# The matrix memory's masked exponents move from VectorE to POOL, and its bias into ScalarE's exponentials

### What does this kernel compute?

```python
d = jnp.where(causal, b[..., :, None] - b[..., None, :] + ig[..., None, :], -jnp.inf)
inter = b + m[..., None]
m_t = jnp.maximum(inter, d.max(-1))
s = jnp.einsum('bthd,bshd->bhts', qc, kc) * jnp.exp(d - m_t[..., None])
num = jnp.einsum('bhts,bshe->bhte', s, vc) + ...
h = num / jnp.maximum(jnp.abs(den), jnp.exp(-m_t))[..., None]
```

### What does the change do?

POOL adds the row maxima, broadcast over two tiles, to the two mask tiles in one instruction of 128x512. ACT then takes one exponential per tile, with the column term as its bias. DVE's two instructions per step (128x256 each) go. POOL's queue now holds, for each step, the DMA's issue and the add of the step before; its first add waits for a semaphore that DVE sends after the attention.

```diff
+            def masked_max(l, n):
+
+                sq, x, d = lsteps(l)[n]
+                ns = len(STILES[sq])
+                pool.wait_ge(sig(f"lmax{n % 2}"), 128 * l + 16 * (n // 2 + 1))
+                if n >= 2:
+                    weighted(pool, l, n - 2)
+                pool.tensor_tensor(lw[n % 2][:, ns - 2:ns, :], lmax[:, n % 2, :].unsqueeze(1).broadcast_to([P, 2, T]),
+                                   lmask[:, d, :, :], ALU.add).then_inc(sig("lw"), 1)
...
                         pool.wait_ge(sig("lexp"), 16 * l + n - 1)
                     pool.dma_start(lmax[:, n % 2, :], mrow_out[l, x, d, sq * T:(sq + 1) * T].partition_broadcast(P)
                                    ).then_inc(sig(f"lmax{n % 2}"), 16)
+                    if n == 0:
+                        pool.wait_ge(sig("lmask"), 16 * (l + 1))
+                        pool.wait_ge(sig("pairs_done"), l + 1)
+                    else:
+                        masked_max(l, n - 1)
+                masked_max(l, len(lsteps(l)) - 1)
...
                     L.wait("lw", 16 * l + n + 1)
-                    own = lw[n % 2][:, ns - 2:ns, :]
-                    for i in range(ns - 2):
-                        L.go(act.activation(lw[n % 2][:, i, :], lmax[:, n % 2, :], ACT.Exp,
-                                            bias=lc[:, STILES[sq][i], 0, d, x:x + 1], scale=-1.0))
-                    L.send(act.activation(own, own, ACT.Exp, scale=-1.0), "lexp")
+                    for i in range(ns):
+                        w = lw[n % 2][:, i, :]
+                        ins = act.activation(w, lmax[:, n % 2, :] if i < ns - 2 else w, ACT.Exp,
+                                             bias=lc[:, STILES[sq][i], 0, d, x:x + 1], scale=-1.0)
+                        if i < ns - 1:
+                            L.go(ins)
+                        else:
+                            L.send(ins, "lexp")
...
-                S(dve.memset(stat[:, 0:20], 1.0))
+                L.tell(dve.memset(stat[:, 0:20], 1.0), "pairs_done")
...
-                def exponents(n):
-
-                    sq, x, d = steps[n]
-                    ns = len(STILES[sq])
-                    L.wait(f"lmax{n % 2}", 128 * l + 16 * (n // 2 + 1))
-                    if n >= 2:
-                        weighted(dve, l, n - 2)
-                    for i in range(2):
-                        a = ns - 2 + i
-                        ins = STT(out=lw[n % 2][:, a, :], in0=lmax[:, n % 2, :], scalar=lc[:, STILES[sq][a], 0, d, x:x + 1],
-                                  in1=lmask[:, d, i, :], op0=ALU.subtract, op1=ALU.max)
-                        if i == 0:
-                            L.go(ins)
-                        else:
-                            L.send(ins, "lw")
...
-                exponents(0)
                 for n in range(len(steps)):
-                    if n + 1 < len(steps):
-                        exponents(n + 1)
                     weights(n)
```

More of the change, by code:

```diff
@@ L2803, in _ @@
                 attend_pairs(l)
-                S(dve.memset(stat[:, 0:20], 1.0))
+                L.tell(dve.memset(stat[:, 0:20], 1.0), "pairs_done")
                 L.wait("lem_ready", l + 1)
-                L.wait("lmask", 16 * (l + 1))
                 lc = temp[:, 672:736].rearrange("p (t w d h) -> p t w d h", t=4, w=2, d=2)
```

### Where does the old version spend its time?

The page is one execution under the profiler, slowest core; times in us unless marked ns, Lnnn a source line. Parts: engine busy times, 40 slices in busy tenths (PEclk is TensorE's granted clock), DMA queues, the critical chain, the costliest instruction groups (busy, mean ns, idle before and its releaser), DMA issues.

```text
span 2448.9 us, 34871 instructions
## 1 busy us (share of the span) xinstructions
PE 2367.0 (97%) x13346; PEld 1985.7 (81%) x13370; DVE 1681.2 (69%) x1943; ACT 1235.3 (50%) x1473; POOL 442.5 (18%) x377
## 2 busy tenths in 40 slices
PE   9999999999999998799999999889999999999998
PEld 7669998869998865678888888578888888888887
DVE  6556774466764667567645357758888888888887
ACT  5454344544333446332221134547777777777775
POOL 0003541004520000011002510003222221221222
PEclk9999999999998999799999999999999999999999
DMA  6574554414552311135555323028989989989995
GB/s 234 209 262 163 176 189 143 154 59 164 179 200 82 121 65 24 42 112 198 197 198 197 139 88 129 18 89 327 369 337 359 373 330 363 367 336 372 352 360 202
DMA packets 73252, 506.75 MB, mean 207 GB/s; under 512 B 8696, under 2 KB 9336, under 8 KB 13440
## 3 DMA queue, kind: packets, MB, share of 16 engines
q1 hardware_dynamic: 70704, 496.68, 55.2%
q0 software_dynamic: 2384, 7.84, 1.2%
HBM read 503.41 MB, written 1.08 MB: 206 GB/s over the span
## 4 chain that ended last, share of the span: by engine, by line
PE 89%; DVE 5%; ACT 3%; issue 2%; DMA 1%; POOL 0%; DVEq 0%; ACTq 0%; POOLq 0%
PE ps L479 85%; PE ps L544 1%; PE ps L1269 1%; DVE ring_r L2250 1%; DMA areaB<-mrow_out 1%; PE ps L800 1%; DVE temp L2588 1%; DVE h L2224 1%; ACT ring_hi L1582 0%; DVE temp L2315 0%; PE ps L649 0%; DVE h_r L2218 0%; ACT h L1631 0%; DVE h L2837 0%; ACT temp L2049 0%
## 5 line engine op out<-in xcount | busy, mean ns | idle before, releaser
L1582 ACT ACTIVATE ring_hi<-ring 128x2048 fp32r<-128x2048 f32 (+1 forms) x429 | 807.4, 1883 | 548.3 <-PE ps L479 330.4
L3023 DVE TENSOR_TENSOR ring_r<-ring,ring_hi 128x2048 fp32r<-128x2048 f32 x264 | 614.5, 2337 | 108.7 <-ACT ring_hi L1582 105.4
L2250 DVE TENSOR_TENSOR ring_r<-ring,ring_hi 128x2048 fp32r<-128x2048 f32 (+2 forms) x165 | 379.7, 2306 | 171.6 <-ACT ring_hi L1582 158.1
L479 PE MATMUL ps<-extra_r,ring_hi 128*128 128x256 f32 (+1 forms) x1432 | 459.7, 321 | 2.0 <-POOL h_r L1456 1.5
L479 PE MATMUL ps<-extra_r,ring_r 128*128 128x256 f32 (+1 forms) x1432 | 456.8, 319 | 0.0
L479 PE MATMUL ps<-h_r,ring_hi 128*128 128x256 f32 (+2 forms) x1400 | 444.5, 317 | 0.0
L479 PE MATMUL ps<-ring_hi,extra_r 128*128 128x512 f32 (+2 forms) x1104 | 426.2, 386 | 3.5 <-DVE ring_r L2250 2.3
L479 PE MATMUL ps<-ring_hi,areaA_r 128*128 128x512 f32 x1056 | 417.5, 395 | 0.6 <-DVE ring_r L3023 0.5
L479 PE MATMUL ps<-ring_r,areaA_r 128*128 128x512 f32 x1056 | 412.5, 391 | 0.0
L479 PEld LDWEIGHTS ps<-extra_r,ring_hi 128*128 128x128 f32 x1432 | 273.0, 191 | 24.9 <-DVE h_r L2218 3.0
L479 PEld LDWEIGHTS ps<-extra_r,ring_r 128*128 128x128 f32 x1432 | 272.9, 191 | 18.8
(11 more groups left out here) (377 smaller groups left out, 3014.1 us busy)
## 6 DMA issues: line engine op xcount, KB each, us to landing
ring<-in_experts SPq DMA_DIRECT2D x264, 1024.0 KB, 4.9
ring<-in_stream SPq DMA_DIRECT2D x200, 1024.0 KB, 4.8
ring<-in_stream SPq DMA_DIRECT2D x10, 512.0 KB, 3.6
areaB<-mrow_out POOLq DMA_DIRECT2D x24, 128.0 KB, 3.2
ring<-in_stream SPq DMA_DIRECT2D x2, 576.0 KB, 3.8
res<-in_xT SPq DMA_DIRECT2D x2, 512.0 KB, 4.1
res<-in_ctxT POOLq DMA_DIRECT2D x1, 1024.0 KB, 7.7
h<-in_consts POOLq DMA_DIRECT2D x2, 512.0 KB, 5.1
```

What stands on the lines that cost most here:

```text
L479: return pe.matmul(o, l, r, start=start, stop=stop, skip_group_check=True)
L1582: return act.activation(dst, src, ACT.Copy)
L2250: L.send(TTN(ring_lo[:, s, 0:n], ring[:, s, 0:n], ring_hi[:, j % HIS, 0:n].bitcast(F32), ALU.subtract), "weights_lo")
L3023: TTN(ring_lo[:, s, :], ring[:, s, :], ring_hi[:, j % HIS, :].bitcast(F32), ALU.subtract).then_inc(sig("weights_lo"), 1)
```

### What were the times without the change?

| | |
|---|---|
| time, median of 3 | 2451.15 us (2449.63 to 2452.38) |
| the profiled execution's own time | 2450.67 us |
| its span in the trace | 2448.9 us |
| busy share of the span: PE, DVE, ACT, POOL | 97%, 69%, 50%, 18% |
| stretch 938.00 to 1000.50 us, layer 0's steps: PE, DVE, ACT, POOL busy | 43.27, 42.16, 34.55, 7.53 us |
| the same stretch: granted TensorE clock | 0.80 |
| stretch 1561.60 to 1592.70 us, layer 1's steps: PE, DVE, ACT, POOL busy | 22.54, 22.04, 17.34, 3.23 us |
| the same stretch: granted TensorE clock | 1.00 |

### What was expected?

The prediction took a loop over two buffers as the limit, turned by the change into a serial ring in POOL's queue. Layer 1's 10 us and layer 0's 7.5 us added to 2451 gave about 2469 us, range 2459 to 2482.

### Faster or slower?

The kernel now needs 0.57% more time.

The changed kernel takes 2464.64 us (median of 5 runs, 2460.55 to 2465.74) beside 2450.15 us for the kernel before (median of 5, 2448.96 to 2452.38). The ratio is 1.0057 with a 95% interval of 1.0046 to 1.0069: slower by 14.5 us, a small change, clear of the noise. The profiled execution of the changed kernel has a span of 2462.8 us, 13.9 us above the span of before.

A forecast was written before the change was run, and what follows sets the result against it.

The forecast's parts named there:

- a serial ring in POOL's queue: POOL's queue, both layers: add, exponentials, issue and next add run serially without overlap; 4.3 us a step with four tiles.
- PE has nothing else to do there: Both layers' stretches: PE has no other work, so all 17.5 us added reach the end.
- The step's sum: One step with four tiles: add 1.51, exponentials 1.7, issue 0.54 starting 0.3 later, handovers 0.25; 4.3 us.
- The add was priced at 1.51 us: POOL's add in each step: 1.51 us, as another two-operand instruction of 128x512 takes.
- the two other handovers: Waits between engines in each step, besides the 0.3 us before the issue: 0.25 us together, an estimate.
- With two tiles the step: Layer 0's steps with two tiles: 3.5 us each.
- the 10 forecast: Layer 1: 7 x 4.3 = 30 us instead of 21.3, about 1 us more at its start; 10 us longer.
- 7.5 us was predicted: Layer 0: 58 us instead of 53.5, plus 1 us at the start and perhaps 2 us of ACT's other work.
- ACT's other work in the ring: Layer 0: ACT's other work now falls into the ring, perhaps 2 us.
- The start: Start of each layer's steps: about 1 us more.
- DVE's freed time: DVE was no limit; the strongest counter-case had its freed 21 us shorten the weights' wait, about 2443 us; faster 0.05.
- The rival that the instructions are longer: Experiments' rival: add 1.28 against 0.88 us, four exponentials 1.71 against 1.42, on the path whatever the order; no chance given.

### Why was the prediction right?

The main cause of the outcome is a serial ring in POOL's queue: add, ACT's exponentials, the next DMA's issue, the next add, 3.88 us a step with four tiles where the kernel before took 3.04 in layer 1. The prediction said so: the issue of step n+1 waits for the exponentials of step n-1, the add of step n stands behind it, and so neighbouring steps no longer overlap. Three runs show it. With four buffers for the row maxima and the issues two steps ahead, and the same instructions, the kernel took 2446.56 us, where the changed one takes 2464.64 and the kernel before 2450.2. With only the issues moved to ACT's queue it took 2450.58 us. With the add doubled, the links of 3.88 us became 5.47 us long and the kernel took 2490.67 us. In layer 1 the ring's own length makes up most of the loss: without the one link in which ACT was late, its adds would take 26.0 us from first to last, where DVE's exponents took 21.3. In layer 0 the ring costs time by putting ACT's late work in line, as the third point below says.

- **Time.** 2469 us was predicted, 2464.64 measured, with the direction right: +18 forecast, +14.5 us measured. That PE has nothing else to do there, so that all of it reaches the end, held too: the two stretches got 13.4 us longer and the span of the profiled execution 13.9.
- **The step's sum was too large.** 4.3 us was predicted for a step with four tiles; it is 1.28 + 0.03 + 1.71 + 0.29 + 0.55 + 0.02 = 3.88 us. The add was priced at 1.51 us by another two-operand instruction of 128x512 on POOL, and takes 1.28; the two other handovers were estimated at 0.25 us together and take 0.05. With two tiles the step is 3.09 us, 3.5 predicted. Over seven links that is 2.9 of the 4.2 us by which layer 1 (5.8 us longer) stayed under the 10 forecast. Most of the rest is the last link, which has no issue in it and took 2.66 us, and the part behind it, 0.7 us shorter than before; one link in which ACT came late, 4.69 us, works against them.
- **Layer 0 came out right by two errors.** 7.5 us was predicted, 7.6 measured. Without ACT's delays the links from first to last add sum to 8 x 3.88 + 6 x 3.09 + 2.65 = 52.2 us, where 58 was predicted (from 7 links with four tiles and 8 with two, though there are 8, 6 and a last one without an issue), and that is no longer than the 53.5 us before the change. ACT's other work in the ring (table loads, sums, copies of the mixed tiles) was put at 2 us. The three links in which it came late, each time behind a wait for PE, last 5.63, 8.07 and 5.20 us instead of 3.88, 3.88 and 3.09: 8 us. That the two errors cancel to 7.5 against 7.6 us is luck.
- **The start.** About 1 us later per layer was predicted; it is 1.0 us in both.
- **DVE's freed time brought nothing.** The prediction called it no limit. DVE is busy 18.75 us in layer 1's stretch of the changed kernel and 23.71 before, and the stretch is longer.
- **The rival that the instructions are longer.** With DVE making the add in one instruction (0.69 us, 0.19 less than the two that it replaces), ACT taking the fourth exponential and POOL only issuing, the kernel took 2449.30 us beside 2450.2: no measurable difference. ACT's longer exponentials with DVE's part unchanged were not run. What POOL's slower add costs inside a loop over two buffers alone was not separated, since ACT's issue is also quicker than POOL's.

The longest link, changed kernel, layer 0 (start us, us): two groups of 14 matmuls of PE, the first early in the stretch and the second the one that ACT waits for, then 2.56 us of table loads of ACT before the exponentials that the ring is waiting for:

```profile
942.52 1.83 PE L479 MATMUL ps<-areaA,h 128*128 128x129 f32 x14 [0.90 <-DVE h L2839]
...
961.16 3.23 PE L479 MATMUL ps<-areaA,h 128*128 128x129 f32 x14 [2.63 <-DVE areaA L2857]
...
964.42 0.17 ACT L2085 ACTIVATE stat<-ps 128x2 f32<-128x2 f32 x1 [2.29 <-PE ps L479]
964.61 1.28 ACT L1638 ACT_TABLE_LOAD   x1
965.91 0.30 ACT L1638 ACTIVATE stat<-stat,eps 128x4 f32<-128x4 f32 x1
966.31 1.28 ACT L1627 ACT_TABLE_LOAD   x1
...
968.52 0.89 ACT L2049 ACTIVATE h<-areaB,temp 128x256 f32<-128x256 f32 x2
```

The add of that step was done at 964.28; the exponentials start 4.2 us later. PE's group at 961.16 began right behind DVE instructions that had waited for a maximum of 0.94 instead of 0.15 us (the last section has it), and took 3.23 us instead of 1.83 at a granted clock of 0.53, close to the lower level of 1.2 GHz, after 2.63 us of idle time. From these numbers, some 2.2 us (0.79 + 1.40, an estimate) of this link's extra 4.2 may lie there.

The granted clock of TensorE, as a share of its full speed, in layer 1's stretch is 0.98 before and 0.90 in the changed kernel, and PE's busy time rose from 22.69 to 25.86 us there; in layer 0 the clock is 0.78 and 0.77. The links of 3.88 us hold no PE work and no DVE work, so neither the clock nor a held DVE instruction can have lengthened them. Nor does the clock follow the ring: with four buffers it is 1.00 in layer 1, but with the issues on ACT's queue, where the kernel lost nothing, it is 0.91, with PE busy for 24.60 us. In the four links in which ACT came late (the three of layer 0 and one of layer 1 with 4.69 us, together some 9 us above the bare ring), the slower clock and the held DVE instructions may have a part; how much in all four was not measured.

### What carries over to other kernels?

Before work moves to an idle engine, read what its queue already holds: an engine that is 18% busy may still be the one that issues the transfers that this work waits for. An instruction put behind an issue that waits for the previous step's consumer makes one ring out of stages that overlapped, and its length is the sum of all links, whichever engines they are on. The cure tried here is to let the issue run further ahead (more buffers) or to issue from the engine that frees the buffer; a faster instruction would not have opened the ring. With DVE's 0.69 us for the add, a link would by the sum still take 3.29 us (an estimate, not run), against 3.04 us a step before.

### What did the runs show of the hardware that was not expected?

A DVE instruction on a few elements can be held up for the whole of a POOL add. The maximum of 128x4 elements in SBUF, which takes 0.15 to 0.17 us in the kernel before, beside POOL's adds in the changed kernel's timeline of layer 0:

```profile
959.13 1.28 POOL L1478 TENSOR_TENSOR areaB<-areaB,h 128x512 f32<-128x512 f32 x1
959.49 0.94 DVE L2854 TENSOR_TENSOR stat<-stat,temp 128x4 f32<-128x4 f32 x1
...
979.93 1.54 DVE L2854 TENSOR_TENSOR stat<-stat,temp 128x4 f32<-128x4 f32 x1
980.16 1.28 POOL L1478 TENSOR_TENSOR areaB<-areaB,h 128x512 f32<-128x512 f32 x1
...
1004.48 0.17 DVE L2854 TENSOR_TENSOR stat<-stat,temp 128x4 f32<-128x4 f32 x1 [3.02 <-ACT stat L2085]
```

The add at 959.13 ends at 960.41, the maximum at 960.43; the add at 980.16 ends at 981.44, the maximum at 981.47. The one at 1004.48, with no add beside it, takes 0.17 us. Nine of the twelve maxima are held so. DVE's multiplications that read one operand from PSUM are not: two that began at 1596.42, under the add of 1596.03, took 1.29 us together, as elsewhere. The Trainium skill, "SBUF — State Buffer", section "SBUF: two separate sides", says that DVE and GpSimd (POOL) share one pair of SBUF ports as an exclusive lock for the whole instruction, which a DVE operation with two SBUF inputs needs against a GpSimd operation that reads SBUF. The trace agrees with that for the maximum at 959.49. The same section of the Trainium skill also says that whichever starts first gets the pair; the maximum at 979.93 is recorded as starting 0.23 us before the add, while POOL's DMA issue ran (979.59 to 980.14), and was held all the same. With the issues two steps ahead, maxima that start as long before an add are not held, and a running issue makes no difference: one at 1565.84, with no issue running and the add at 1566.08, takes 0.16 us, and this one, under an issue, 0.15 us:

```profile
971.52 0.56 POOL L1510 DMA_DIRECT2D areaB<-mrow_out  x1 [3.29 <-ACT h L2050]
...
971.86 0.15 DVE L2855 TENSOR_TENSOR stat<-stat,temp 128x4 f32<-128x4 f32 x1
...
972.11 1.28 POOL L1478 TENSOR_TENSOR h<-areaB,h 128x512 f32<-128x512 f32 x1
```

So the issue alone does not hold DVE. The add of 980.16 had nothing left to wait for but the issue ahead of it, while the add of 972.11 also waited for DVE's weights, which ended at 971.95; whether that is why the maximum at 979.93 was held and the other was not stays open. The holding does not explain the loss of the links of 3.88 us, which contain no DVE instruction. In the two runs that cleared the ring it is nearly gone as well, since add and maximum seldom met: none of the twelve maxima is held with the issues two steps ahead (0.153 to 0.166 us), and one of the twelve with the issues on ACT's queue (0.86 us). So its share in the four late links was not isolated.

POOL's add against DVE's on the same 128x512 operands is 1.28 against 0.69 us, a ratio of 1.85. The Trainium skill, "GPSIMD Engine Reference", section "3.1 Elementwise — side-by-side cycle accounting", gives 1.96 for an add of 2048 float32 elements; at 512 the trace is near it.
